# Value projection of a two-layer encoder trunk: two weight units per product

## The chip, the cores and the metric

The program runs on one core of one Trainium2 chip. The metric is the device time of one execution in microseconds (us). An engine is named as the profile names it: PE is TensorE, PEld its weight loads, DVE is VectorE, ACT is ScalarE, POOL is GpSimd and SP is SyncE.

## The reference

A trunk of two layers works on 256 tokens of width 1024, in float32. Each layer is a half-step SwiGLU network, an attention block with two kinds of heads, and a second half-step network, each followed by a layer norm. What matters here is the attention block (cut):

```python
for l in range(DEPTH):                                   # DEPTH = 2
    x = layer_norm(ALPHA * x + 0.5 * swiglu(x, ...))
    h = x @ w_in[l]                                      # 1024 -> 3072 columns
    qa, ka, va, qb, kb, vb = jnp.split(h, cuts, axis=-1) # 512 columns each
    oa = stick_breaking_attention(qa, ka, va)            # 8 heads of 64, causal
    ob = chunked_rel_attention(qb, kb, vb, rel_bias[l])  # 8 heads of 64, softmax in a band
    mixed = jnp.concatenate([head_rmsnorm(oa), head_rmsnorm(ob)], axis=-1)
    x = layer_norm(ALPHA * x + mixed @ w_out[l])
    x = layer_norm(ALPHA * x + 0.5 * swiglu(x, ...))
```

`va` and `vb` are the values. Their projection is the part that is changed.

## The kernel before

**Numbers in two parts.** Every float32 operand of a large product is split into a high part and a low part, and TensorE forms high·high, high·low and low·high into the same accumulator (`three`, the helper that records lines L1172 to L1174). ScalarE makes the high part of a weight (`split_hi`, L438) and VectorE the low part (`split_lo`, L763, or `split_lo_into`, L769). A product can start once the low part is there.

**Units.** Weights come from memory as units of 128 partitions x 2048 values (1 MB). A unit of the input projection holds 256 output columns for all 1024 inputs, that is 8 blocks of 128 inputs (`KC`). There are 12 units in the input projection, numbered 0 to 11 here. Units 0 to 7 are queries and keys, 8 and 9 are the values of the stick-breaking heads (part 0), 10 and 11 those of the banded softmax heads (part 1). Four units of the output projection follow ("W_out 0 to 3"). Raw weights land in three slots. The split weights `w_hi` and `w_lo` have room for four units (places 0 to 3), of which the units of the input projection use places 0 to 2 in turn.

**Order.** Nothing is scheduled at run time. Each engine has a program written out by hand and runs it in that order, and semaphores tie the programs together. TensorE waits on `lo_ready` for the low part of the unit that it needs, on `unit_evac` for a bank whose result has been copied out, and `unit_used` tells ScalarE that a unit's place may be filled again. SyncE loads a raw slot when VectorE is done with the unit in it.

**The value projection.** `rows` takes one unit: x is the stationary operand (128 inputs x 128 tokens), 256 weight columns stream past it. For each of the two token blocks it issues 8 x 3 = 24 products of 256 columns, so that one unit gives both token blocks in the two halves of one PSUM bank. ScalarE copies each unit's bank to `v` (`evacuate`, L607). The function `attention` of TensorE puts pieces of attention work between the halves of the units: `sb_scores` and `sb_sums` for the stick-breaking heads, `ca_scores` and `ca_turn` (scores and transposes of the softmax heads), `values` (weights times v) and `head_means`.

**The other engines at that place.** VectorE's `attention` does, in this order: the softplus of the stick-breaking scores, the low part of units 7, 8 and 9 between them, then the scores of the softmax heads (`scores`: add the bias, maximum, negate), the low part of unit 10, more scores, a softplus, two `normalise`, two more `scores`, and then the low part of unit 11. `ca_turn(0)` waits for the fifth of the `scores` additions.

The products already have the wide form at one other place: `row_products` (through `plain`, L1301) forms units 0 and 1 together, with 512 moving columns out of places 3 and 0.

Of the kernel before, what the change touches and what calls it, by code (L numbers as in the profile page):

```python
# [23 lines left out]
ACT = mybir.ActivationFunctionType  # L24
# [4 lines left out]
P = 128  # L29
# [8 lines left out]
KC = D // P  # L38
# [51 lines left out]
W_OUT_AT = (0, 3, 1, 2)  # L90
# [32 lines left out]
def trunk(nc, x_in, xT_in, stream, ln_gb, mix_g, rel_band, out):  # L123
    ctx = ExitStack()
    with ctx:
# [102 lines left out]
        q_turned = sem("q_turned")  # L228
        wsum_done = sem("wsum_done")
# [196 lines left out]
        def _(act):  # L426
# [33 lines left out]
            def split_hi_at(l, rel):  # L460
                split_hi(l, rel, SLOT[rel], FILLED[rel])

            def w_out_hi(l, i):

                rel = ATT0 + WIN_UNITS + i
                split_hi(l, rel, SLOT[rel], FILLED[rel], into=W_OUT_AT[i], after=ATT0 + (9, 9, 10, 11)[i])

# [126 lines left out]
            def evacuate(l, a):  # L594
# [7 lines left out]
                elif kind == "k":  # L602
                    nc.scalar.activation(kT[:, 4 * part + 2 * half:4 * part + 2 * half + 2, :], two,
                                         ACT.Copy).then_inc(unit_evac, 1)
                else:
                    c0 = 512 * part + 256 * half
                    nc.scalar.activation(v[:, :, c0:c0 + 256], two, ACT.Copy).then_inc(unit_evac, 1)  # L607
# [69 lines left out]
            def attention(l):  # L677
                r = phase(l, 1) - 1
                split_hi_at(l, ATT0 + 2)
# [4 lines left out]
                split_hi_at(l, ATT0 + 3)  # L684
# [5 lines left out]
                split_hi_at(l, ATT0 + 4)  # L690
                for a in range(2, 4):
                    evacuate(l, a)
                    split_hi_at(l, ATT0 + a + 3)
                log_keep(l, 0)
                softplus_hi(l, 0)
                for b in range(4):
# [8 lines left out]
                    split_hi_at(l, ATT0 + 7 + b)  # L705
# [3 lines left out]
                evacuate(l, 8)  # L709
# [3 lines left out]
                split_hi_at(l, ATT0 + 11)  # L713
                softmax_exp(l, 3)
                evacuate(l, 9)
# [7 lines left out]
                evacuate(l, 10)  # L723
                head_rstd(l, 0, 0)
                head_rstd(l, 0, 1)
                w_out_hi(l, 2)
                turned(l, 4)
                evacuate(l, 11)
                turned(l, 5)
                mixed_hi(l, 0, 0)  # L730
                w_out_hi(l, 3)
                square(l, 1, 0)
                mixed_hi(l, 0, 1)
                square(l, 1, 1)
                head_rstd(l, 1, 0)
# [24 lines left out]
        def _(dve):  # L760
# [273 lines left out]
            def split_lo_at(l, rel):  # L1034
                split_lo(l, rel, SLOT[rel])
# [71 lines left out]
            def attention(l):  # L1107
                for rel in range(2, 7):
                    split_lo_at(l, ATT0 + rel)
                softplus(l, 0)  # L1110
                softplus_lo(l, 0)
                for b in range(4):
# [6 lines left out]
                    split_lo_at(l, ATT0 + 7 + b)  # L1119
# [8 lines left out]
                split_lo_at(l, ATT0 + 11)  # L1128
# [10 lines left out]
                mix(l, 0, 0)  # L1139
                w_out_lo(l, 2)  # L1140
                mixed_lo(l, 0, 0)
                mix(l, 0, 1)
# [26 lines left out]
        def _(pe):  # L1169
# [464 lines left out]
```

## Time and profile before

| | |
|---|---|
| median of 3 runs | 986.75 us (986.54 to 987.31) |
| the profiled execution's own time | 986.51 us |
| span of that execution | 984.7 us |
| mean granted TensorE clock | 0.997 |
| PE busy | 965.2 us (98%) in 6744 products |
| PEld busy | 892.4 us (91%) |
| DVE busy | 808.8 us (82%) |
| ACT busy | 559.7 us (57%) |
| POOL busy | 21.1 us (2%) |
| DMA | 184.14 MB, mean 187 GB/s |

The span runs from the first to the last instruction; the execution's own time is 1.8 us longer. A product's length in the trace is modelled and overlaps its neighbours, so its cost is read from the distance between the starts of two products. Two executions of this kernel differ by some tenths of a microsecond.

### The profile page before, as it was taken

The page shows a single profiled execution, that of the slowest core. Times are in us where ns is not written, and L with a number is a line of the kernel's source. Part 1 is how long each engine was busy: PE and PEld are TensorE (multiplying, and loading weights), DVE is VectorE, ACT ScalarE, POOL GpSimd, SP SyncE. Part 2 cuts the span into 40 slices and gives each one's busy share as a digit, 9 for nine tenths or more (in the row PEclk, how much of TensorE's full clock was granted, in tenths as well). Part 3 has the DMA queues.
Part 4 walks back from the last instruction along what each step waited for, and adds up shares of the span by engine and source line. Part 5 has one row for each costly group of instructions (what it writes and reads, how often), then busy time and mean ns, then how long its engine had stood idle before and what let it go on. Part 6 is the DMA issues. An engine that isn't in the chain of part 4 may idle for free.

```text
span 984.7 us, 17315 instructions
## 1 busy us (share of the span) xinstructions
PE 965.2 (98%) x6744; PEld 892.4 (91%) x6744; DVE 808.8 (82%) x882; ACT 559.7 (57%) x611; POOL 21.1 (2%) x53
## 2 busy tenths in 40 slices
PE   6999999999999999999999999999999999999996
PEld 6999999899888999999989999998998889999996
DVE  5998887854888998887889988878469889988875
ACT  4655554557875655554565555544688656555543
POOL 1000000001000000000000000000010000000000
PEclk9999999999999999999999999999999999999998
DMA  8556645653244556454626684544624436645541
GB/s 332 215 207 243 240 171 172 214 214 129 92 162 156 201 202 226 171 215 172 239 80 221 213 298 171 213 172 171 214 87 164 152 155 214 226 169 216 173 154 43
DMA packets 33788, 184.14 MB, mean 187 GB/s; under 512 B 3792, under 2 KB 3792, under 8 KB 18640
## 3 DMA queue, kind: packets, MB, share of 16 engines
q1 hardware_dynamic: 32112, 173.55, 49.3%
q0 software_dynamic: 1488, 9.45, 2.3%
q8 instruction: 31, 0.51, 0.2%
q10 hardware_dynamic: 144, 0.52, 0.1%
q14 instruction: 13, 0.11, 0.0%
HBM read 182.46 MB, written 1.05 MB: 186 GB/s over the span
## 4 chain that ended last, share of the span: by engine, by line
PE 92%; DVE 5%; DMA 1%; ACT 1%; issue 0%; POOL 0%; DVEq 0%; SPq 0%; POOLq 0%
PE bank L1172 28%; PE bank L1173 28%; PE bank L1174 28%; PE bank L1301 7%; PE bank L1230 1%; DVE qT L869 1%; DVE soft_t L1058 1%; DMA raw<-stream 1%; PE bank L1484 1%; DVE xn L888 1%; DVE xT_lo L830 1%; DVE mx L1061 1%; DVE xn L856 1%; DVE w_lo L763 0%; DVE soft_t L1074 0%
## 5 line engine op out<-in xcount | busy, mean ns | idle before, releaser
L1172 PE MATMUL bank<-xT_hi,w_hi 128*128 128x256 f32 x1488 | 421.5, 283 | 0.0
L1174 PE MATMUL bank<-xT_hi,w_lo 128*128 128x256 f32 x1488 | 421.1, 283 | 0.0
L1173 PE MATMUL bank<-xT_lo,w_hi 128*128 128x256 f32 x1488 | 421.0, 283 | 0.0
L763 DVE TENSOR_TENSOR w_lo<-raw,w_hi 128x2048 fp32r<-128x2048 f32 x109 | 249.7, 2291 | 72.2 <-ACT w_hi L438 71.9
L438 ACT ACTIVATE w_hi<-raw 128x2048 fp32r<-128x2048 f32 x122 | 232.9, 1911 | 129.7 <-PE bank L1174 128.3
L1172 PEld LDWEIGHTS bank<-xT_hi,w_hi 128*128 128x128 f32 x1488 | 285.3, 192 | 3.9 <-issue 0.7
L1173 PEld LDWEIGHTS bank<-xT_lo,w_hi 128*128 128x128 f32 x1488 | 285.3, 192 | 3.0
L1174 PEld LDWEIGHTS bank<-xT_hi,w_lo 128*128 128x128 f32 x1488 | 285.3, 192 | 0.0
L1172 PE MATMUL bank<-w_hi,h_hi 128*128 128x512 f32 x284 | 111.4, 392 | 0.0
L1173 PE MATMUL bank<-w_lo,h_hi 128*128 128x512 f32 x284 | 111.4, 392 | 0.0
L1174 PE MATMUL bank<-w_hi,h_lo 128*128 128x512 f32 x284 | 110.5, 389 | 0.0
L509 ACT ACTIVATE scratch<-bank 128x512 f32<-128x512 f32 x41 | 24.5, 598 | 121.1 <-PE bank L1174 120.0
L1172 PE MATMUL bank<-w_hi,xT_hi 128*128 128x256 f32 (+1 forms) x192 | 64.1, 334 | 0.0
L1174 PEld LDWEIGHTS bank<-w_hi,h_lo 128*128 128x128 f32 x284 | 53.4, 188 | 11.7
L807 DVE TENSOR_TENSOR w_lo<-stick_t,w_hi 128x1536 fp32r<-128x1536 f32 x36 | 63.1, 1752 | 0.8 <-ACT w_hi L451 0.8
L1172 PEld LDWEIGHTS bank<-w_hi,h_hi 128*128 128x128 f32 x284 | 53.6, 189 | 9.3
L1173 PEld LDWEIGHTS bank<-w_lo,h_hi 128*128 128x128 f32 x284 | 53.6, 189 | 8.4
L1173 PE MATMUL bank<-w_lo,xT_hi 128*128 128x256 f32 (+1 forms) x192 | 61.1, 318 | 0.0
L1174 PE MATMUL bank<-w_hi,xT_lo 128*128 128x256 f32 (+1 forms) x192 | 61.1, 318 | 0.0
L930 DVE SCALAR_TENSOR_TENSOR soft_t<-scratch,bank 128x512 f32<-128x512 f32 x41 | 28.2, 687 | 36.6 <-PE bank L1174 36.4
L442 ACT ACTIVATE w_hi<-raw 128x1024 fp32r<-128x1024 f32 x36 | 38.2, 1060 | 26.5 <-PE bank L1174 26.5
L451 ACT ACTIVATE w_hi<-stick_t 128x1536 fp32r<-128x1536 f32 x36 | 53.0, 1473 | 0.0
(151 smaller groups left out, 1197.4 us busy)
## 6 DMA issues: line engine op xcount, KB each, us to landing
raw<-stream SPq DMA_DIRECT2D x110, 1024.0 KB, 4.9
raw<-stream SPq DMA_DIRECT2D x108, 512.0 KB, 4.6
lnp<-ln_gb POOLq DMA_DIRECT2D x6, 1024.0 KB, 5.2
band<-rel_band POOLq DMA_DIRECT2D x2, 1024.0 KB, 9.1
xn<-x POOLq DMA_DIRECT2D x1, 1024.0 KB, 7.4
out<-xn SPq DMA_DIRECT2D x4, 256.0 KB, 2.0
qT<-xT SPq DMA_DIRECT2D x1, 512.0 KB, 4.9
qT<-xT ACTq DMA_DIRECT2D x1, 512.0 KB, 5.0
```

Of the source, the lines that this page charges most:

```text
L438: nc.scalar.activation(w_hi[:, at(slot if into is None else into)], raw[:, slot, :], ACT.Copy).then_inc(hi_ready, 1)
L442: nc.scalar.activation(w_hi[:, at(1, seven(0, 2))], raw[:, 1, 512:1536], ACT.Copy).then_inc(hi_part, 1)
L451: nc.scalar.activation(w_hi[:, at(1, seven(4, 3))], wsum[:, 1024:2560], ACT.Copy).then_inc(hi_ready, 1)
L509: nc.scalar.activation(sg, bank[0][:, :], ACT.Silu).then_inc(silu_done, 1)
L763: nc.vector.tensor_tensor(w_lo[:, at(slot)], raw[:, slot, :], w_hi[:, at(slot)].bitcast(F32), ALU.subtract).then_inc(lo_ready, 1)
L807: nc.vector.tensor_tensor(w_lo[:, c], wsum[:, 1024:2560], w_hi[:, c].bitcast(F32), ALU.subtract).then_inc(lo_ready, 1)
L830: nc.vector.tensor_tensor(xT_lo[:, part[0], part[1]], bank[g][:, :].rearrange("p (c t) -> p c t", c=4), xT_hi[:, part[0], part[1]].bitcast ...
L930: nc.vector.scalar_tensor_tensor(out=h_pair, in0=sg.rearrange(four, c=2, b=2), scalar=0.5, in1=source[:, :].rearrange(four, c=2, b=2), op0 ...
L1172: nc.tensor.matmul(o, w[0], x[0], start=start, stop=False, skip_group_check=again)
L1173: nc.tensor.matmul(o, w[0], x[1], start=False, stop=False, skip_group_check=again)
L1174: return nc.tensor.matmul(o, w[1], x[0], start=False, stop=stop, skip_group_check=again)
L1301: return nc.tensor.matmul(o, w, x, start=start, stop=stop, skip_group_check=True)
```

## The change

Units 8 and 9 are now formed together, and so are 10 and 11. A product streams 512 columns, 256 out of each of two weight places that lie 4096 values apart in the tile; a token block fills one PSUM bank. `value_rows` (new) replaces `rows`: for each part and each token block it issues 8 x 3 products of 512 columns, in two halves of 12. Each pair needs both its units split before its first product. ScalarE copies one token block of 512 columns at a time (`evacuate_v`, new), and the semaphore `v_block` tells it that the first block of a pair is done. `values` waits for both token blocks of its part.

To have the two units of a pair in places that one access pattern reaches, the units get other places (`W_IN_AT`), and the waits on a free place follow (`W_IN_AFTER`). Two units of W_out swap places, and the splits of W_out 2 and 3 move behind other work on ScalarE and VectorE.

```diff
-W_OUT_AT = (0, 3, 1, 2)
+W_OUT_AT = (0, 3, 2, 1)
+W_IN_AT = (3, 0, 2, 0, 1, 3, 2, 1, 0, 3, 2, 1)
+W_IN_AFTER = {5: 1, 6: 2, 7: 4, 8: 3, 9: 5, 10: 6, 11: 7}
...
+            def evacuate_v(l, part, tb):
+
+                act.wait_ge(*((unit_used, used(l, ATT0 + 9 + 2 * part)) if tb else (v_block, 2 * l + part + 1)))
+                nc.scalar.activation(v[:, tb, 512 * part:512 * part + 512], bank[tb][:, :],
+                                     ACT.Copy).then_inc(unit_evac, 1)
...
-            def rows(l, rel, slot, out_bank, halves=(0, 1)):
-
-                pe.wait_ge(lo_ready, split(l, rel))
-                for tb in halves:
-                    for kc in range(KC):
-                        w = slice(kc * 256, (kc + 1) * 256)
-                        t = slice(tb * P, (tb + 1) * P)
-                        last = three(out_bank[:, tb * 256:(tb + 1) * 256], (xT_hi[:, kc, t], xT_lo[:, kc, t]),
-                                     (w_hi[:, at(slot, w)], w_lo[:, at(slot, w)]), kc == 0, kc == KC - 1)
-                if halves[-1] == 1:
-                    last.then_inc(unit_used, 1)
+            def value_rows(l, part, tb, half):
+
+                a = 8 + 2 * part
+                if half == 0:
+                    pe.wait_ge(unit_evac, l * WIN_UNITS + (a + tb - 1))
+                    pe.wait_ge(lo_ready, split(l, ATT0 + a + 1))
+                t = slice(tb * P, (tb + 1) * P)
+                c0 = UW if part == 0 else 0
+                w = [tile[:, :].rearrange("p (s c) -> p s c", s=2)[:, :, c0:c0 + UW] for tile in (w_hi, w_lo)]
+                o = bank[tb][:, :].rearrange("p (s c) -> p s c", s=2)
+                for kc in range(4 * half, 4 * half + 4):
+                    c = slice(kc * 256, (kc + 1) * 256)
+                    last = three(o, (xT_hi[:, kc, t], xT_lo[:, kc, t]), (w[0][:, :, c], w[1][:, :, c]),
+                                 kc == 0, kc == KC - 1)
+                if half == 1:
+                    last.then_inc(*((unit_used, 2) if tb else (v_block, 1)))
...
                 if part == 0:
                     pe.wait_ge(wm_done, l * 6 + (4, 6)[i])
-                    pe.wait_ge(unit_evac, l * WIN_UNITS + (9 + i))
+                    pe.wait_ge(unit_evac, l * WIN_UNITS + 10)
                 else:
                     pe.wait_ge(pt_done, l * 6 + (5, 6)[i])
-                    pe.wait_ge(unit_evac, l * WIN_UNITS + (11 + i))
+                    pe.wait_ge(unit_evac, l * WIN_UNITS + 12)
...
-                for b in range(4):
+                for b in range(3):
                     w_in(l, 5 + b, (0,))
                     sb_sums(l, b)
-                    if b == 3:
-                        ca_scores(l, 0)
                     w_in(l, 5 + b, (1,))
-                    if b == 2:
-                        sb_scores(l, 4)
+                sb_scores(l, 4)
+                value_rows(l, 0, 0, 0)
+                sb_sums(l, 3)
+                ca_scores(l, 0)
+                value_rows(l, 0, 0, 1)
                 ca_scores(l, 2)
-                w_in(l, 9, (0,))
+                value_rows(l, 0, 1, 0)
                 sb_sums(l, 4)
                 ca_scores(l, 4)
-                w_in(l, 9, (1,))
+                value_rows(l, 0, 1, 1)
                 sb_sums(l, 5)
                 ca_turn(l, 0)
-                w_in(l, 10, (0,))
+                value_rows(l, 1, 0, 0)
                 values(l, 0, 0)
                 values(l, 0, 1)
                 ca_turn(l, 1)
-                w_in(l, 10, (1,))
+                value_rows(l, 1, 0, 1)
                 head_means(l, 0)
                 ca_turn(l, 2)
-                w_in(l, 11, (0,))
+                value_rows(l, 1, 1, 0)
                 ca_turn(l, 3)
                 ca_turn(l, 4)
-                w_in(l, 11, (1,))
+                value_rows(l, 1, 1, 1)
                 ca_turn(l, 5)
                 values(l, 1, 0)
```

On ScalarE and VectorE the places of the splits of units 2 to 11 in the program stay; only where they write changes.

The first place is on TensorE, layer 0, where the value projection begins, behind `sb_scores(4)` (`qT,kT`). Names in brackets are the semaphores waited for. Before:

```order
L1301 MATMUL bank2<-qT,kT 128x256 [waits w_done]
L1301 MATMUL bank3<-qT,kT 128x256
L1301 MATMUL bank2<-qT,kT 128x256
L1301 MATMUL bank3<-qT,kT 128x256
L1172 MATMUL bank0<-w_hi,xT_hi 128x256 [waits lo_ready,unit_evac]
```

With the change:

```order
L1317 MATMUL bank2<-qT,kT 128x256 [waits w_done]
L1317 MATMUL bank3<-qT,kT 128x256
L1317 MATMUL bank2<-qT,kT 128x256
L1317 MATMUL bank3<-qT,kT 128x256
L1183 MATMUL bank0<-w_hi,xT_hi 128x512 [waits lo_ready,unit_evac]
```

The first product stands at the same place; its wait on `lo_ready` asked for unit 8 and now asks for unit 9.

The second place is on TensorE too, where part 1 begins, behind the first transpose of the softmax heads (`table,soft_t`). Before:

```order
L1301 MATMUL bank3<-hl_lo,neg_r 128x2x128
L1484 MATMUL bank6<-table,soft_t 128x128 [waits sa_done,pn_done]
L1484 MATMUL bank6<-table,soft_t 128x128 x3
L1172 MATMUL bank0<-w_hi,xT_hi 128x256 [waits lo_ready,unit_evac]
L1173 MATMUL bank0<-w_lo,xT_hi 128x256
```

With the change:

```order
L1317 MATMUL bank3<-hl_lo,neg_r 128x2x128
L1500 MATMUL bank6<-table,soft_t 128x128 [waits sa_done,pn_done]
L1500 MATMUL bank6<-table,soft_t 128x128 x3
L1183 MATMUL bank0<-w_hi,xT_hi 128x512 [waits lo_ready,unit_evac]
L1184 MATMUL bank0<-w_lo,xT_hi 128x512
```

Here the wait on `lo_ready` asked for unit 10 and now asks for unit 11.

The third place is on ScalarE at the end of the attention block. `v` is the copy of the second token block (before: of unit 11), `soft_t` the last copies of transposes, `xT_hi` the high part of the mixed heads, `ez<-bank0` and `ez<-bank1` the squares of the softmax heads. Before:

```order
L438 ACTIVATE w_hi<-raw 128x2048 [waits unit_used,raw_ready2]
L667 ACTIVATE soft_t<-bank6 128x2x256 [waits x_done]
L607 ACTIVATE v<-bank1 128x2x256 [waits unit_used]
L667 ACTIVATE soft_t<-bank7 128x2x256 [waits x_done]
L675 ACTIVATE xT_hi<-qT 128x512 [waits mix_done,unit_used]
L438 ACTIVATE w_hi<-raw 128x2048 [waits unit_used,raw_ready1]
L653 ACTIVATE ez<-bank0 128x512 [waits mix_done,o_done]
L675 ACTIVATE xT_hi<-qT 128x512 [waits mix_done,unit_used]
L653 ACTIVATE ez<-bank1 128x512 [waits mix_done,o_done]
L659 ACTIVATE ez<-bank2,eps 128x512 [waits ss_done]
```

With the change:

```order
L678 ACTIVATE soft_t<-bank6 128x2x256 [waits x_done]
L617 ACTIVATE v<-bank1 128x512 [waits unit_used]
L678 ACTIVATE soft_t<-bank7 128x2x256 [waits x_done]
L686 ACTIVATE xT_hi<-qT 128x512 [waits mix_done,unit_used]
L444 ACTIVATE w_hi<-raw 128x2048 [waits unit_used,raw_ready2]
L664 ACTIVATE ez<-bank0 128x512 [waits mix_done,o_done]
L686 ACTIVATE xT_hi<-qT 128x512 [waits mix_done,unit_used]
L664 ACTIVATE ez<-bank1 128x512 [waits mix_done,o_done]
L444 ACTIVATE w_hi<-raw 128x2048 [waits unit_used,raw_ready1]
L670 ACTIVATE ez<-bank2,eps 128x512 [waits ss_done]
```

Of the two splits (`w_hi<-raw`) that of W_out 2 now stands four instructions later and that of W_out 3 three.

## Rows read from the trace of the kernel before

**Rows 1.** The chain that ended last, of the page: shares of the span.

```profile
PE 92%; DVE 5%; DMA 1%; ACT 1%; issue 0%; POOL 0%; DVEq 0%; SPq 0%; POOLq 0%
```

**Rows 2.** Busy time by stage, value stage of both layers: length, engines' busy us, clock, DMA.

```profile
246.03:286.32 40.29, 39.36 (x330) 35.47 (x328) 35.26 (x51) 33.01 (x65) 2.04 (x5) 1.00 0.39 132
730.20:770.50 40.30, 39.37 (x331) 35.47 (x329) 35.27 (x51) 33.06 (x65) 2.04 (x5) 1.00 0.36 132
```

**Rows 3.** TensorE's waits over the whole span: us in total, times, longest us.

```profile
PE bank L1484 <- DVE soft_t L1058: 1.9, 2, 0.9
```

**Rows 4.** Timeline of PE, 512- and 256-column products: start us, length us, instruction.

```profile
200.30 0.39 PE L1301 MATMUL bank<-w_hi,xT_hi 128*128 128x512 f32 x1
...
203.50 1.98 PE L1301 MATMUL bank<-w_hi,xT_lo 128*128 128x512 f32 x8
205.31 0.28 PE L1172 MATMUL bank<-xT_hi,w_hi 128*128 128x256 f32 x1
...
208.06 0.29 PE L1174 MATMUL bank<-xT_hi,w_lo 128*128 128x256 f32 x1
```

**Rows 5.** Timeline of PE in layer 0's value stage, starts of its pieces.

```profile
246.03 0.39 PE L1172 MATMUL bank<-w_hi,xT_hi 128*128 128x256 f32 x1
...
249.80 1.16 PE L1301 MATMUL bank<-kT,qT 64*128 64x128 f32 x16
250.89 0.39 PE L1172 MATMUL bank<-w_hi,xT_hi 128*128 128x256 f32 x1
...
264.61 0.63 PE L1484 MATMUL bank<-table,soft_t 128*128 128x128 f32 x4 [0.93 <-DVE soft_t L1058]
264.99 0.36 PE L1172 MATMUL bank<-w_hi,xT_hi 128*128 128x256 f32 x1
...
276.28 0.36 PE L1172 MATMUL bank<-w_hi,xT_hi 128*128 128x256 f32 x1
```

**Rows 6.** Timeline of DVE there: low parts of units 9 and 11, work between.

```profile
245.38 2.29 DVE L763 TENSOR_TENSOR w_lo<-raw,w_hi 128x2048 fp32r<-128x2048 f32 x1 [1.59 <-ACT w_hi L438]
...
251.08 0.69 DVE L1058 TENSOR_TENSOR soft_t<-bank,band 128x512 f32<-128x512 f32 x1 [0.32 <-PE bank L1301]
...
261.31 0.69 DVE L1047 TENSOR_TENSOR sp_lo<-stick_t,sp_hi 128x512 fp32r<-128x512 f32 x1 [1.27 <-ACT sp_hi L628]
...
263.79 0.68 DVE L1058 TENSOR_TENSOR soft_t<-bank,band 128x512 f32<-128x512 f32 x1
...
267.00 2.28 DVE L763 TENSOR_TENSOR w_lo<-raw,w_hi 128x2048 fp32r<-128x2048 f32 x1
```

**Rows 7.** Timeline of ACT: high parts of 9 and 11, last copy to v, first head root.

```profile
243.45 1.90 ACT L438 ACTIVATE w_hi<-raw 128x2048 fp32r<-128x2048 f32 x1
...
262.64 1.91 ACT L438 ACTIVATE w_hi<-raw 128x2048 fp32r<-128x2048 f32 x1
...
283.19 0.60 ACT L607 ACTIVATE v<-bank 128x512 f32<-128x512 f32 x1 [1.72 <-PE bank L1174]
...
290.45 0.69 ACT L659 ACTIVATE ez<-bank,eps 128x512 f32<-128x512 f32 x1 [1.40 <-PE bank L1301]
```

**Rows 8.** Timeline of PE, from the last transpose to the output projection.

```profile
282.99 0.60 PE L1484 MATMUL bank<-table,soft_t 128*128 128x128 f32 x4
283.52 2.87 PE L1301 MATMUL bank<-soft_t,v 128*64 128x256 f32 x32
286.32 0.50 PE L1172 MATMUL bank<-w_hi,xT_hi 128*128 128x512 f32 x1
...
289.39 1.88 PE L1301 MATMUL bank<-ez,table 128*128 128x512 f32 x4
```

**Rows 9.** Timeline of PE at the start of the program.

```profile
9.06 2.05 PE L1301 MATMUL bank<-xT_hi,w_hi 128*128 128x256 f32 x8 [9.06 <-ACT w_hi L747]
...
14.02 1.12 PE L1301 MATMUL bank<-xT_hi,w_lo 128*128 128x256 f32 x8
14.97 2.08 PE L1301 MATMUL bank<-xT_lo,w_hi 128*128 128x256 f32 x16
```

More of the change, by code:

```diff
@@ L228, in trunk @@
         q_turned = sem("q_turned")
+        v_block = sem("v_block")
         wsum_done = sem("wsum_done")
@@ L458, in split_second_hi, with w_in_hi @@
                     nc.scalar.activation(w_hi[:, at(into, c)], raw[:, 1, c], ACT.Copy).then_inc(done, 1)
-            def split_hi_at(l, rel):
-                split_hi(l, rel, SLOT[rel], FILLED[rel])
+            def w_in_hi(l, a):
+                split_hi(l, ATT0 + a, SLOT[ATT0 + a], FILLED[ATT0 + a], into=W_IN_AT[a],
+                         after=ATT0 + W_IN_AFTER.get(a, a - 3))
             def w_out_hi(l, i):
                 rel = ATT0 + WIN_UNITS + i
-                split_hi(l, rel, SLOT[rel], FILLED[rel], into=W_OUT_AT[i], after=ATT0 + (9, 9, 10, 11)[i])
+                split_hi(l, rel, SLOT[rel], FILLED[rel], into=W_OUT_AT[i], after=ATT0 + (9, 9, 11, 11)[i])
             def x_hi(count, g):
@@ L601, in evacuate @@
                                          ACT.Copy, scale=QSCALE).then_inc(unit_evac, 1)
-                elif kind == "k":
+                else:
                     nc.scalar.activation(kT[:, 4 * part + 2 * half:4 * part + 2 * half + 2, :], two,
                                          ACT.Copy).then_inc(unit_evac, 1)
-                else:
-                    c0 = 512 * part + 256 * half
-                    nc.scalar.activation(v[:, :, c0:c0 + 256], two, ACT.Copy).then_inc(unit_evac, 1)
+            def evacuate_v(l, part, tb):
+                act.wait_ge(*((unit_used, used(l, ATT0 + 9 + 2 * part)) if tb else (v_block, 2 * l + part + 1)))
+                nc.scalar.activation(v[:, tb, 512 * part:512 * part + 512], bank[tb][:, :],
+                                     ACT.Copy).then_inc(unit_evac, 1)
             def log_keep(l, b):
@@ L708, in attention @@
                 log_keep(l, 5)
-                evacuate(l, 8)
+                evacuate_v(l, 0, 0)
                 softplus_hi(l, 5)
@@ L712, in attention @@
                 weights(l, 4)
-                split_hi_at(l, ATT0 + 11)
+                w_in_hi(l, 11)
                 softmax_exp(l, 3)
-                evacuate(l, 9)
+                evacuate_v(l, 0, 1)
                 weights(l, 5)
@@ L734, in attention @@
                 square(l, 1, 1)
+                w_out_hi(l, 3)
                 head_rstd(l, 1, 0)
@@ L1107, in attention @@
             def attention(l):
-                for rel in range(2, 7):
-                    split_lo_at(l, ATT0 + rel)
+                for a in range(2, 7):
+                    w_in_lo(l, a)
                 softplus(l, 0)
@@ L1139, in attention @@
                 mix(l, 0, 0)
+                mix(l, 0, 1)
+                mixed_lo(l, 0, 0)
                 w_out_lo(l, 2)
-                mixed_lo(l, 0, 0)
-                mix(l, 0, 1)
                 mixed_lo(l, 0, 1)
@@ L1490, in w_in @@
                     pe.wait_ge(unit_evac, l * WIN_UNITS + (a - 1))
-                f = rows if W_IN[a][0] == "v" else columns
-                f(l, ATT0 + a, SLOT[ATT0 + a], bank[a % 2], halves)
+                columns(l, ATT0 + a, W_IN_AT[a], bank[a % 2], halves)
             def attention(l):
```

25 lines of the change are left out of this document (12 added, 13 removed).

## Prediction

> **What bounds the kernel now.** The chain that ended last comes first: 92% of it is TensorE [rows 1]. So a shorter program for TensorE shortens the time, provided that TensorE never has to wait for it. The busy times by stage say how close the others are: in the 40.29 us of the value stage TensorE works 39.36 us, VectorE 35.26 and ScalarE 33.01, with the clock granted in full, and the second layer shows the same to 0.02 us [rows 2]. I therefore work out layer 0 and count it twice. VectorE and ScalarE have hardly any slack there, so the order in which they deliver matters more than their sums. TensorE's waits over the whole span give the one place where it shows: 0.9 us per layer before the first transpose of the softmax heads, behind a VectorE addition [rows 3]. What is left to read is the timeline: when each split of units 9 and 11 ends [rows 6], and when TensorE would ask for it [rows 5].
>
> **What a wide product saves.** The distance of starts is the price. From the product at 200.30 to the one at 205.31 there are 22 steps of 512 columns, 0.2277 us each; from 205.31 to 208.06 there are 23 steps of 256 columns, 0.1196 us each [rows 4]. The wide ones are `row_products`, which already takes its 512 columns out of two weight places with x stationary, so this is the very form that is added. Half a unit was 24 x 0.1196 = 2.87 us and becomes 12 x 0.2277 = 2.73 us: 0.14 us less. There are eight halves per layer, 1.12 us, and 2.25 us in both layers. That the second weight place adds nothing is in the row; bounds for the step are 0 (no gain) and 0.2 us per half.
>
> The Trainium skill (TensorE: Matmul & The Clock Gate, section Back-to-back issue gap) puts the isolated gap at the full clock at columns / 2.4 plus 2.5 ns. By that the merged product would save only the 2.5 ns, an estimated 0.24 us per layer instead of 1.12. The row disagrees (11.5 ns saved per product), and the row decides.
>
> **The first pair is asked for too early.** Before, TensorE reached the first product of the value stage at 246.03 and needed unit 8 [rows 5]. Now it needs unit 9 at the same moment. VectorE's low part of unit 9 runs from 245.38 for 2.29 us, to 247.67 [rows 6]. It stands where it stood in VectorE's program, and its start is set by the high part at 243.45 [rows 7], which ScalarE reached in its own order: the row names no idle time before it, so the earlier free place that the new table allows brings it nothing. From an addition's end on VectorE (263.79 + 0.68 = 264.47) to TensorE's start behind it (264.61) it takes 0.14 us [rows 5, 6]. So TensorE starts at 247.81 and pauses 1.78 us. Bounds: 1.6 (hand-over at nothing) and 2.0.
>
> Queued behind that wait on TensorE are `sb_sums(3)` and `ca_scores(0)`. The latter ended at 250.89, 4.86 us after the stage's first product [rows 5]; now 247.81 + 4.86 - 0.14 = 252.53, 1.64 us later. VectorE waits for it: its scores began at 251.08 after 0.32 us of idling for TensorE [rows 6].
>
> **The second pair is asked for far too early.** From that start to the end of the low part of unit 11 VectorE has a fixed chain: 251.08 to 267.00 + 2.28 = 269.28, 18.20 us with one wait in it, 1.27 us for ScalarE, which itself hangs on VectorE's softplus [rows 6]. Moved by 1.64 it ends at 270.92. The high part of unit 11, at 262.64 [rows 7], is long there, and its free place isn't what holds it. Before, TensorE needed unit 11 only at 276.28; what stood at 264.99, right behind the first transpose, was unit 10 [rows 5]. Now that place needs unit 11. TensorE starts there at 270.92 + 0.14 = 271.06, which is 6.07 us later than before. The transpose in front still waits for VectorE's addition and goes at 264.61 + 1.64 = 266.25 for 0.38, so the pause itself is 266.63 to 271.06, 4.43 us.
>
> **Can it be given back?** From 264.99 to the end of the attention block TensorE had no wait that the view of its waits lists [rows 3]; it simply works on. Everything behind the pause is TensorE's own work, and the others follow TensorE there. The four halves of part 1 are shorter by 4 x 0.14 = 0.56. Two small things differ at the end. `values` of part 1 used to start at 283.52 while ScalarE was still copying the last unit, which it did from 283.19 for 0.60 [rows 7, 8]; now all heads need both token blocks, so it starts 283.79 + 0.14 - 283.52 = 0.41 us later (bounds 0 and 0.8, if the copy stands behind a transpose's copy). And the first 12 products of the output projection took 289.39 - 286.32 = 3.07 us instead of 2.73 [rows 8], partly for a mix of heads that VectorE will now have finished; I take 0.2 back (bounds 0 and 0.34). The moved splits of W_out 2 and 3 cost nothing as long as ScalarE's idle time covers them: one split more, 1.91 us, now stands between the last copy and the first head root, which waited 1.40 us for TensorE [rows 7]. Without that cover the roots would come 0.5 us late, the upper bound. The other table entries only permit earlier writes, and no row shows a split that waited for its place in this stretch.
>
> **The sum.** Per layer 6.07 - 0.56 + 0.41 - 0.20 = 5.72 us (the first part's savings are inside the 6.07: they shorten TensorE's way to a wait). Two layers: 11.44. The profiled execution took 986.51, 0.24 under the median, so 997.95 and by the median 998.2 us. Slower by 1.2%; a measurement of this kernel can tell about 0.2% from no change.
>
> **Rivals.** (1) *The splits are there in time*, and only the saving is left: 986.75 - 2.25 = 984.5, faster. For it speaks that four weight places in place of three let ScalarE begin earlier. It decides if the low part of unit 11 ends by about 265, when TensorE is through with the transpose. Against it: VectorE would have to do it 4 us before its turn, and the unit's place in its program is unchanged. 5 in 100.
>
> (2) *The pause costs the clock as well.* At the start of the program, after 9.06 us without a product, the first 24 products of 256 columns took until 14.02, 4.96 us in place of 2.87, and the next eight 0.95 [rows 9]. If a pause of 4.43 us with only four transposes before it brings that back, each layer pays up to 2.09 us more: 1000.3 with one layer, 1002.4 with both. The full clock in the value stage [rows 2] was granted with no pause over 0.9 us [rows 3], so no row here says which. 25 in 100. The Trainium skill (TensorE: Matmul & The Clock Gate, section Why this matters for your kernels) says that a pause between bursts of products can return the engine to its half clock; no stretch of this trace with a pause of that length inside the program shows whether it does.
>
> (3) *The first pause isn't passed on.* VectorE's chain has 1.27 us of waiting in it, and if the 1.64 us vanish there, the low part of unit 11 ends at 269.28 as before. Then each layer costs 5.72 - 1.64 = 4.08: 994.9. Against it: the wait hangs on VectorE's own result, so it moves along. 12 in 100.
>
> **How the numbers follow.** The forecast, 998.2, has 55 in 100, with its own range 996.5 to 999.5 from the bounds of the small terms. Rivals 2, 3 and 1 have 25, 12 and 5. The last 3 are for pauses so short that they cancel the saving, within 0.2%. The range reaches from just under rival 3 to just over rival 2, 994.5 to 1002.6. Faster 0.05, same 0.03, slower 0.92.
>
> **What would show it.** In the profile after: a wait of the first 512-column product on the low part of unit 9 of 1.8 us, and one of about 4.4 us behind the first transpose on the low part of unit 11, each twice, both put down to VectorE's split; starts of the new products 0.228 us apart; everything from there to the end of the block 5 to 6 us late; no new wait before the output projection. Wrong it would be if a split stood earlier in time than the trace of before has it, if the clock falls after the longer pause, or if VectorE, kept waiting for TensorE, makes the output projection wait too.

## The result, and the profile after

| | before | after |
|---|---|---|
| median of 5 runs | 986.74 us | 1004.15 us |
| lowest to highest | 986.54 to 987.31 | 1001.92 to 1004.42 |
| profiled execution | 986.51 (span 984.7) | 1004.37 (span 1002.6) |
| mean granted clock of TensorE | 0.997 | 0.990 |

The change makes the kernel slower: ratio 1.017, 95% interval 1.0159 to 1.0181. The forecast was 998.2 with a range up to 1002.6, so the direction was right and the size was not: about 6 us are missing from the sum, and the time lies outside the range. The table gives the first hint of where they are. The mean clock is lower by 0.007 over the span, and 0.007 of 1000 us is 7 us of engine clock that was not granted, though part of that fell while TensorE waited anyway.

The chain that ended last, which was 92% TensorE [rows 1], now has more of VectorE in it:

```profile
PE 88%; DVE 8%; ACT 2%; issue 1%; DMA 1%; POOL 0%; DVEq 0%; SPq 0%; POOLq 0%; ACTq 0%
```

TensorE's waits (us in total, times, longest us) show where. Before, the only wait in the value stage was the one behind the softmax addition [rows 3].

```profile
PE bank L1183 <- DVE w_lo L780: 11.8, 4, 4.2
...
PE bank L1500 <- DVE soft_t L1069: 2.5, 2, 1.3
...
PE bank L1317 <- ACT v L617: 0.7, 2, 0.3
```

Four waits for a low part, two per layer, together 11.8 us, and the longest 4.2: these are the two pauses that were forecast. The timeline of TensorE (start us, length us, instruction, idle time in brackets) gives their places. It holds the start of the program, then layer 0 from the first wide product to the output projection, then the same places of layer 1 (cut; where a line stands at the end of the stretch that was asked for, its count holds only the products inside that stretch):

```profile
14.69 2.08 PE L1317 MATMUL bank<-xT_lo,w_hi 128*128 128x256 f32 x16
...
247.52 0.47 PE L1183 MATMUL bank<-w_hi,xT_hi 128*128 128x512 f32 x1 [1.72 <-DVE w_lo L780]
...
252.22 0.51 PE L1183 MATMUL bank<-w_hi,xT_hi 128*128 128x512 f32 x1
...
265.93 0.63 PE L1500 MATMUL bank<-table,soft_t 128*128 128x128 f32 x4 [1.26 <-DVE soft_t L1069]
270.75 0.77 PE L1183 MATMUL bank<-w_hi,xT_hi 128*128 128x512 f32 x1 [4.19 <-DVE w_lo L780]
271.31 0.63 PE L1184 MATMUL bank<-w_lo,xT_hi 128*128 128x512 f32 x1
271.73 0.63 PE L1185 MATMUL bank<-w_hi,xT_lo 128*128 128x512 f32 x1
...
275.97 1.35 PE L1317 MATMUL bank<-stick_t,v 128*64 128x256 f32 x12
...
291.48 2.84 PE L1317 MATMUL bank<-soft_t,v 128*64 128x256 f32 x32 [0.34 <-ACT v L617]
294.25 0.50 PE L1183 MATMUL bank<-w_hi,xT_hi 128*128 128x512 f32 x1
...
297.12 1.02 PE L1317 MATMUL bank<-ez,table 128*128 128x512 f32 x2
...
739.69 0.55 PE L1183 MATMUL bank<-w_hi,xT_hi 128*128 128x512 f32 x1 [1.72 <-DVE w_lo L780]
...
744.10 0.40 PE L1317 MATMUL bank<-sp_hi,neg_r 128*128 128x512 f32 x1
...
764.51 0.76 PE L1183 MATMUL bank<-w_hi,xT_hi 128*128 128x512 f32 x1 [4.18 <-DVE w_lo L780]
...
769.90 1.49 PE L1317 MATMUL bank<-stick_t,v 128*64 128x256 f32 x10
...
788.55 0.50 PE L1183 MATMUL bank<-w_hi,xT_hi 128*128 128x512 f32 x1
```

The reader is to see three things. The pauses are where they were forecast, and as long: 1.72 and 4.19 us from the modelled end of the product before, which is 1.79 and 4.44 us by distances of starts, in which the forecast had 1.78 and 4.43. Behind the second one the products are 0.43 us apart (271.31 to 271.73) where 512 columns took 0.2277 us before [rows 4]; twelve of them last from 270.75 to 275.97, 5.22 us instead of the 2.73 of the forecast. And in layer 1 the twelve products behind the *first*, shorter pause are long as well: 739.69 to 744.10, 4.41 us.

The windows say why. The columns are the stretch in us, its length, the busy time of the five engines (TensorE, its weight load, VectorE, ScalarE, GpSimd, each with its number of instructions), the granted clock, the DMA share and GB/s:

```profile
266.00:268.00 2.00, 0.56 (x4) 0.32 (x4) 1.93 (x4) 2.00 (x7) 0.02 (x1) 1.00 0.01 4
268.00:270.00 2.00, 0.00 (x0) 0.00 (x0) 1.97 (x3) 2.00 (x5) 0.39 (x1) 0.72 0.00 0
270.00:272.00 2.00, 1.25 (x3) 1.10 (x4) 1.97 (x5) 1.58 (x5) 0.00 (x0) 0.50 0.12 16
272.00:274.00 2.00, 2.00 (x6) 1.54 (x6) 0.76 (x2) 0.00 (x0) 0.00 (x0) 0.50 0.85 332
274.00:276.00 2.00, 2.00 (x8) 1.24 (x6) 0.00 (x0) 0.00 (x0) 0.00 (x0) 0.57 0.44 180
...
740.00:742.00 2.00, 2.00 (x6) 1.57 (x5) 0.73 (x2) 1.05 (x2) 0.41 (x1) 0.50 0.03 8
...
768.00:770.00 2.00, 2.00 (x7) 1.10 (x7) 0.00 (x0) 0.00 (x0) 0.00 (x0) 0.50 0.30 127
770.00:772.00 2.00, 2.00 (x20) 1.64 (x22) 0.00 (x0) 0.14 (x1) 0.00 (x0) 0.84 0.03 8
```

In the value stage of before the clock was granted in full throughout [rows 2]. Now it falls from 1.00 to 0.50, the lower of its two levels (1.2 of 2.4 GHz), while TensorE waits in the second pause, and stays there well into the products behind the wait. In the first pause of layer 1 it falls only as the products have begun again: they start at 739.69, and the clock is still 0.97 from 739 to 740. Behind the second pause of layer 1 the low clock reaches even past the twelve products, into the value products of the heads (0.84 in 770 to 772).

VectorE's part of the forecast can be read from its timeline:

```profile
245.08 2.29 DVE L780 TENSOR_TENSOR w_lo<-raw,w_hi 128x2048 fp32r<-128x2048 f32 x1 [1.59 <-ACT w_hi L444]
...
252.40 0.69 DVE L1069 TENSOR_TENSOR soft_t<-bank,band 128x512 f32<-128x512 f32 x1 [1.95 <-PE bank L1317]
...
268.32 2.28 DVE L780 TENSOR_TENSOR w_lo<-raw,w_hi 128x2048 fp32r<-128x2048 f32 x1
```

The low part of unit 9 stands at 245.08, 0.30 us ahead of before [rows 6]. Nearly all of that comes from the start of the program, which this execution was through 0.28 us sooner (14.69 against 14.97 [rows 9]). With 0.30 added, every place can be laid beside the forecast.

### The profile page after: what moved, and what is told of

Read it like the earlier page. It is cut to its first block, busy times and chain, and to the rows that moved or that the text cites. A ratio compares the mean times of both kernels' runs of the same rounds, so it can differ in the third digit from the quotient of the medians.

```text
span 1002.6 us, 16931 instructions
## 1 busy us (share of the span) xinstructions
PE 969.9 (97%) x6552; PEld 886.4 (88%) x6552; DVE 808.8 (81%) x882; ACT 560.2 (56%) x611; POOL 21.0 (2%) x53
## 4 chain that ended last, share of the span: by engine, by line
PE 88%; DVE 8%; ACT 2%; issue 1%; DMA 1%; POOL 0%; DVEq 0%; SPq 0%; POOLq 0%; ACTq 0%
PE bank L1183 27%; PE bank L1184 26%; PE bank L1185 26%; PE bank L1317 7%; DVE w_lo L780 2%; ACT w_hi L444 1%; DVE mx L1072 1%; PE bank L1246 1%; DVE soft_t L1069 1%; DVE qT L880 1%; DMA raw<-stream 1%; DVE xn L899 1%; DVE xT_lo L841 1%; DVE xn L867 1%; PE bank L1500 0%
## 5 line engine op out<-in xcount | busy, mean ns | idle before, releaser
L774 DVE TENSOR_TENSOR w_lo<-raw,w_hi 128x2048 fp32r<-128x2048 f32 x89 | 203.9, 2291 | 44.2 <-ACT w_hi L444 43.9
L780 DVE TENSOR_TENSOR w_lo<-raw,w_hi 128x2048 fp32r<-128x2048 f32 x30 | 68.7, 2289 | 30.5 <-ACT w_hi L444 30.5
L1183 PE MATMUL bank<-w_hi,xT_hi 128*128 128x512 f32 x128 | 55.2, 431 | 11.8 <-DVE w_lo L780 11.8
L1184 PE MATMUL bank<-w_lo,xT_hi 128*128 128x512 f32 x128 | 52.6, 411 | 0.0
```

Of the source, the lines that this page charges most:

```text
L774: nc.vector.tensor_tensor(w_lo[:, at(slot)], raw[:, slot, :], w_hi[:, at(slot)].bitcast(F32), ALU.subtract).then_inc(lo_ready, 1)
L780: nc.vector.tensor_tensor(w_lo[:, at(into)], raw[:, slot, :], w_hi[:, at(into)].bitcast(F32), ALU.subtract).then_inc(lo_ready, 1)
L1183: nc.tensor.matmul(o, w[0], x[0], start=start, stop=False, skip_group_check=again)
L1184: nc.tensor.matmul(o, w[0], x[1], start=False, stop=False, skip_group_check=again)
```

## The experiments

The theory to test is that the clock, and nothing else, makes the missing 6 us; its main rival is that something in the new order keeps TensorE slow behind the pause (weights, the merged product itself). Two further questions followed: what each pair costs by itself, and whether the change has any use once nobody waits. The runs of before beside all of them had a median of 986.61 to 986.65 us.

**1. Both pauses filled with idle products.** TensorE multiplies x with x, while it would otherwise wait, into a bank that is overwritten later; nothing reads what these products leave. The wait on `w_done` ahead of the sixteen adds no idle time in the trace.

```diff
+            def filler(o, count):
+                for i in range(count):
+                    plain(o[:, :].rearrange("p (c t) -> p c t", c=2), xT_hi[:, i % KC, 0:P], xT_hi[:, 0:2, :],
+                          start=i == 0, stop=i == count - 1)
...
+                filler(bank[6], 6)
                 value_rows(l, 0, 0, 0)
...
+                pe.wait_ge(w_done, l * 6 + 4)
+                filler(bank[4], 16)
                 value_rows(l, 1, 0, 0)
```

> The changed kernel, with idle products of 512 columns put into the two pauses of each layer: 6 into bank 6 before the first product of the value stage, 16 into bank 4 behind the first transpose. Both banks are overwritten later, so nothing that is computed changes; the waits on the splits of units 9 and 11 stay. Theory A (each pause lets TensorE's clock fall to its half level, which is the 6 us that the sum lacks): the clock reads full throughout, the first twelve products of part 1 take 2.8 us in place of 5.2, and the time is 998.2 within 0.8. Theory B (those products are slow by themselves, for weights that VectorE has only just written while transfers run): still 5.2 us for the twelve, 1004 within 1.

Measured: 998.29 us (998.12 to 998.90), ratio 1.0122 (1.0105 to 1.0139), mean clock 0.998 to 0.999. Its timeline of TensorE around the second pause of layer 0:

```profile
266.71 3.92 PE L1322 MATMUL bank<-xT_hi 128*128 128x512 f32 x16
271.14 0.47 PE L1183 MATMUL bank<-w_hi,xT_hi 128*128 128x512 f32 x1 [0.51 <-DVE w_lo L780]
271.44 0.40 PE L1184 MATMUL bank<-w_lo,xT_hi 128*128 128x512 f32 x1
...
274.07 2.87 PE L1322 MATMUL bank<-stick_t,v 128*64 128x256 f32 x32
```

The twelve products take 2.93 us (271.14 to 274.07) and TensorE comes to them no earlier than in the changed kernel: only the clock differs. More work on TensorE makes the kernel 5.9 us faster. In the value stages of both layers every window of 2 us had the clock at 0.99 or above. So the low clock is shown to be the missing 6 us, and the time that the prediction's sum gave, 998.2, is what the changed kernel takes when the clock holds.

**2 to 4. Which pair costs what.** A constant in `value_rows`, `evacuate_v` and `values` lets the units of a part be taken one by one again, 256 columns each out of its own weight place, with the waits that go with them. The first kernel keeps part 0 wide, the second part 1, the third none, so that the other places and the other order of splits stand alone.

```diff
+WIDE = (True, False)        # second kernel (False, True), third (False, False)
...
             def value_rows(l, part, tb, half):
...
+                if not WIDE[part]:
+                    if half == 0:
+                        pe.wait_ge(unit_evac, l * WIN_UNITS + (a + tb - 1))
+                        pe.wait_ge(lo_ready, split(l, ATT0 + a + tb))
...
```

> The changed kernel with units 10 and 11 formed one by one as before, so that only the first pair is wide. Only the pause for unit 9 (1.7 us) is left. Theory A: VectorE's scores start 1.6 us late and carry it to the first transpose, so 1.6 us per layer, 990.0, and up to 1.7 more in each layer where the clock falls at that pause, 990.0 to 993.4. Theory B: 990.0, as the slow products were in part 1.

> The changed kernel with units 8 and 9 formed one by one as before, so that only the second pair is wide. The pause for unit 9 is gone; the one for unit 11 stays, 4.4 us, and TensorE reaches and leaves it 1.6 us earlier. Theories A and B alike: 4.1 us per layer for the pause less what the wide products save, and 2.4 us for the slow products, 999.8 within 1. They differ in the clock's row: A has it at half for the slow ones and no others.

> The changed kernel with all four value units formed one by one: the other places, the other order of splits of the output projection and the later free places alone. Theory A and B: 986.7 within 0.5, since no split comes earlier or later than before at the places where TensorE waits. A rival: the moved splits of the output projection cost up to 0.5 us per layer, 987.7.

| | us | ratio to before | TensorE's waits for a low part | mean clock |
|---|---|---|---|---|
| part 0 wide | 989.98 | 1.0039 (1.0025 to 1.0053) | 2, together 3.4 | 0.997 to 0.998 |
| part 1 wide | 999.31 | 1.0133 (1.0116 to 1.0150) | 2, together 8.4 | 0.991 |
| none wide | 986.45 | 0.9998 (0.9988 to 1.0007) | none | 0.997 to 0.999 |

The other places and the other order of splits cost and bring nothing by themselves. The first pair costs 3.4 us, which is its two pauses; the second costs 12.7, of which its two pauses are 8.4 and the clock most of the rest: in the profile with part 1 wide the twelve products behind the pause took 4.55 us in layer 0 (269.42 to 273.97) and 5.32 in layer 1 (759.27 to 764.59), where experiment 1 had 2.93, together 4.0 us more.

**5 and 6. One pause filled.** The first kernel keeps only the six idle products of the first pause, the second only the sixteen of the second.

```diff
 # in the fifth kernel
+                filler(bank[6], 6)
                 value_rows(l, 0, 0, 0)
...
 # in the sixth kernel
+                pe.wait_ge(w_done, l * 6 + 4)
+                filler(bank[4], 16)
                 value_rows(l, 1, 0, 0)
```

> The changed kernel with idle products only in the first pause of each layer (6 of 512 columns into bank 6, overwritten later); the second pause stays as it is. In the profile of the changed kernel the clock also fell at the first pause, in layer 1 alone. Theory A1 (the first pause is part of what costs the clock): 1.7 us less than the changed kernel, 1002.5, and no stretch at half clock before part 1. Theory A2 (only the second pause does it as a rule, and what was seen in layer 1 is rare): no difference, 1003.5 to 1004.2. The first pause alone, in the kernel with one wide pair, showed no low clock.

> The changed kernel with idle products in the second pause of each layer alone; the first pause, 1.7 us, stays empty. Theory A (only the long pause, 4.2 us with four transposes before it, lowers the clock; the one fall that the profile of the changed kernel shows at a first pause is an effect of something else): 998.3 us as with both pauses filled, granted clock 0.998. Theory B (the short pause lowers it too, in some layers): one or two falls of about 1.7 us each, 1000.0 to 1001.7 us, granted clock 0.994 to 0.996, and the twelve products behind the first pause take about 4.4 us instead of 2.73 in a layer where it falls.

With the first filled: 1003.42 us (1002.50 to 1004.34), ratio 1.0168 (1.0152 to 1.0183), clock 0.991, and the half clock only behind the second pauses. That is 0.7 us under the changed kernel with overlapping runs, so by itself it tells nothing about the first pause. It is 5.1 us over the kernel with both filled (998.29), most of it by the falls behind the second pauses: in its profile the twelve products there took 5.39 us in layer 0 and 4.83 in layer 1, against 2.93.

With the second filled: 999.76 us (997.78 to 1000.52), ratio 1.0125 (1.0110 to 1.0141). Its profiled execution, 1000.52, has these windows behind the first pause of layer 0 and of layer 1:

```profile
248.00:250.00 2.00, 2.00 (x7) 1.52 (x6) 0.73 (x2) 0.63 (x1) 0.41 (x1) 0.50 0.00 0
...
740.00:742.00 2.00, 2.00 (x6) 1.51 (x6) 0.69 (x1) 0.63 (x1) 0.20 (x1) 0.50 0.00 0
```

and the twelve products take 4.42 us (247.13 to 251.55) in layer 0 and 4.43 in layer 1. So theory B of this run holds: the clock can fall at a pause of 1.73 us too, at 1.6 us a time (2.82 for the same products in layer 0 of the changed kernel, 247.52 to 250.34). It does not always. The run of 997.78 us had a clock of 0.998 and is as fast as with both pauses filled, the runs of 1000.34 and 1000.52 had 0.996 and 0.995, and the fourth, 999.18, had 0.998. With part 0 alone wide, the same pause of 1.72 us was followed by twelve products in 2.83 us:

```profile
247.79 0.47 PE L1190 MATMUL bank<-w_hi,xT_hi 128*128 128x512 f32 x1 [1.72 <-DVE w_lo L787]
...
250.62 0.39 PE L1337 MATMUL bank<-sp_hi,neg_r 128*128 128x512 f32 x1
```

**7. The splits earlier.** If the pauses are the cost, the cure is to have the low parts of units 9 and 11 done in time. ScalarE's and VectorE's splits move ahead of the softplus work that stands before them.

```diff
                 for b in range(4):            # ScalarE
...
+                        if b == 2:
+                            w_in_hi(l, 9)
...
-                    w_in_hi(l, 7 + b)
+                    if b != 2:
+                        w_in_hi(l, 7 + b)
...
                 evacuate_v(l, 0, 0)
+                w_in_hi(l, 11)
                 softplus_hi(l, 5)
                 softmax_exp(l, 2)
                 weights(l, 4)
-                w_in_hi(l, 11)
...
                 softplus(l, 5)                # VectorE; unit 9 moved as above
+                w_in_lo(l, 11)
                 softplus_lo(l, 5)
...
                 scores(l, 5)
-                w_in_lo(l, 11)
```

> The changed kernel with the splits of units 9 and 11 done earlier: ScalarE makes the high part of unit 9 ahead of the fourth softplus split and that of unit 11 in its wait for the sixth softplus, and VectorE makes each low part right behind the softplus there. TensorE's order is that of the changed kernel. Theory A: both pauses go and with them the low clock; the low part of unit 11 puts 0.8 us before the scores that the first transpose waits for, and the copies cost 0.2 more than the four shorter halves of part 1 give back nothing of, so 0.4 us per layer over the kernel before: 987.5 within 0.8. A rival: VectorE's later softplus split of unit 9's place delays the sums and a pause of 1 us stays per layer: 989.5.

Measured: 992.29 us (992.10 to 995.63), ratio 1.0067 (1.0053 to 1.0080): 12 us better than the changed kernel, and still slower than before. Neither theory gave that time; the rival, by which a split of VectorE delays the sums, came nearer, but the pause it put at 1 us is longer and the one of the softmax has grown as well. Timeline of TensorE in layer 0:

```profile
264.67 0.50 PE L1323 MATMUL bank<-sp_hi,neg_r 128*128 128x512 f32 x1 [1.40 <-DVE sp_lo L1061]
...
267.22 0.81 PE L1506 MATMUL bank<-table,soft_t 128*128 128x128 f32 x4 [1.57 <-DVE soft_t L1072]
267.68 0.77 PE L1189 MATMUL bank<-w_hi,xT_hi 128*128 128x512 f32 x1
268.26 0.63 PE L1190 MATMUL bank<-w_lo,xT_hi 128*128 128x512 f32 x1
...
272.12 1.14 PE L1323 MATMUL bank<-stick_t,v 128*64 128x256 f32 x10
```

No wait for a low part is left, but two others stand close together, a new one of 1.40 us for the softplus of block 5 and, behind it, the old one for the softmax, now 1.57 us instead of 0.93. The twelve products after them run at half clock (4.44 us). In layer 1 the same two waits (1.37 and 1.58 us) did not lower it (2.94 us). The mean clock was 0.997 in this execution, with the one fall, and 0.991 to 0.994 in the four others. That suggests more falls in those, but two of them took no longer (992.18 and 992.29 against 992.10), so it is not shown.

**8 and 9. Products in front of the transpose.** To the seventh kernel is added that TensorE's first products of part 1 move ahead of the transpose that waits for the softmax; the ninth kernel is the same with all units narrow.

```diff
                 sb_sums(l, 5)
-                ca_turn(l, 0)
                 value_rows(l, 1, 0, 0)
+                ca_turn(l, 0)
                 values(l, 0, 0)
```

> As the one with the earlier splits, and TensorE forms the first half of part 1 ahead of the first transpose of the softmax heads, so that it has work while VectorE adds the scores. Theory A: the old wait of 0.9 us per layer goes too, 1.3 us per layer are gained on the kernel before: 984.0 within 0.8. A rival: the sums of the last softplus wait for the low part of unit 11 by as much as is gained: 986.5.

> The same order and the same earlier splits, but all four value units are formed one by one in 256 columns, as before. It tells the wide product's own worth from that of the order. Theory: the order alone gains 0.9 us per layer, 985.0; the wide products add 0.2 to 0.5 us per layer beyond it, since the halves of part 0 end in a wait either way. A rival: the wide products are worth their full 1.1 us per layer once nothing waits, then this one is at 986.2.

Measured: 985.87 us (11 runs, 985.54 to 986.38), ratio 0.9992 (0.9983 to 1.0001), and narrow 986.96 (11 runs, 986.46 to 987.51), ratio 1.0002 (0.9993 to 1.0011). The clock holds in both (0.997 to 0.999). Both missed by about 2 us what was expected of them, because the wait for the softplus of block 5 remains (1.4 us per layer, and 1.1 in the narrow kernel). The rival of the eighth, 986.5 by sums that wait behind the low part of unit 11, came nearer in time and in cause. Wide products against narrow ones in the same order are worth 1.1 us, half of the 2.25 that the spacing of starts gives, of which the wide kernel gives back 0.6 us in longer waits for the softplus and 0.7 in waits of the last value products for ScalarE's copy of v, both layers together.

Where that wait comes from is seen by laying three engines side by side. GpSimd's timeline of the eighth kernel has the mask select of block 3, and then that of block 5:

```profile
250.12 0.41 POOL L402 TENSOR_SCALAR_AFFINE_SELECT stick_t<-stick_t 128x256 f32<-128x256 f32 x1 [1.31 <-ACT stick_t L644]
259.56 2.40 POOL L402 TENSOR_SCALAR_AFFINE_SELECT stick_t<-stick_t 128x256 f32<-128x256 f32 x1 [9.04 <-DVE stick_t L1054]
```

and VectorE's has the low part of unit 11, now ahead of the softplus:

```profile
259.41 2.29 DVE L783 TENSOR_TENSOR w_lo<-raw,w_hi 128x2048 fp32r<-128x2048 f32 x1
262.66 0.69 DVE L1061 TENSOR_TENSOR sp_lo<-stick_t,sp_hi 128x512 fp32r<-128x512 f32 x1 [0.96 <-ACT sp_hi L639]
```

The select of block 5 takes 2.40 us instead of the 0.41 of the other, and ends 0.26 us after the split. The softplus needs the select, and TensorE needs the softplus.

**10. The split behind the softplus.** If the split holds the select up, it has to start after it.

```diff
                 softplus(l, 5)
-                w_in_lo(l, 11)
                 softplus_lo(l, 5)
+                w_in_lo(l, 11)
                 normalise(l, 0)
```

> The kernel early_order (985.87 us) with VectorE's low part of unit 11 moved behind the softplus low part of sums 5. Theory A (GpSimd's mask select is held by VectorE's two-input split when the two run at once): with the softplus part first, nothing of VectorE runs beside the select, which takes 0.41 us again instead of 2.40; the softplus low part then starts near 260.8 instead of 262.66, sums 5 on TensorE stops waiting (1.37 us before), and TensorE waits instead for the low part of unit 11, which ends near 263.7, against 262.9 at which it is asked for: about 0.9 to 1.0 us. Net 0.4 us per layer: 985.0 us. Theory B (the select is long for a reason of its own at that place, such as its own start-up or ScalarE's work beside it): it stays at 2.4 us, the softplus part stays at 262.66, the split behind it ends near 265.6, and TensorE waits 1.4 us and then another 1.5: 989 us, with a chance of a fall of the clock on top.

Measured: 985.75 us (12 runs, 984.61 to 986.27), ratio 0.9988 (0.9979 to 0.9997). GpSimd's timeline:

```profile
260.51 0.41 POOL L402 TENSOR_SCALAR_AFFINE_SELECT stick_t<-stick_t 128x256 f32<-128x256 f32 x1 [9.04 <-DVE stick_t L1054]
263.22 1.56 POOL L402 TENSOR_SCALAR_AFFINE_SELECT stick_t<-stick_t 128x256 f32<-128x256 f32 x1 [2.29 <-ACT stick_t L644]
```

VectorE's timeline has the softplus first and the split behind it:

```profile
261.62 0.69 DVE L1061 TENSOR_TENSOR sp_lo<-stick_t,sp_hi 128x512 fp32r<-128x512 f32 x1 [1.27 <-ACT sp_hi L639]
262.23 2.28 DVE L783 TENSOR_TENSOR w_lo<-raw,w_hi 128x2048 fp32r<-128x2048 f32 x1
```

and TensorE's has the first product of part 1:

```profile
264.66 0.47 PE L1189 MATMUL bank<-w_hi,xT_hi 128*128 128x512 f32 x1 [1.01 <-ACT v L617]
```

Theory A holds. The select of block 5 is back at 0.41 us, and the *next* select, which now falls into the split (262.23 to 264.51), takes 1.56 us and ends at 264.78, again 0.27 us after the split. TensorE no longer waits for the softplus, but 1.01 us in front of part 1. The wait is put down to ScalarE's copy of v, but the low part of unit 11 ends at 264.51 as well, so both are last. The first product of part 1 comes 0.47 us sooner than in the eighth kernel, which had it at 264.21, once the later start of this execution is taken off (15.35 against 14.43 for the 16 products of `xT_lo`). At the transpose behind these products 0.39 us of it are left (267.49 against 266.96), 0.8 us in two layers. The two profiled executions show it: their spans, 984.0 and 983.9 us, differ by 0.8 once the starts are taken off. Of this the medians show only 0.12, and the two intervals overlap. In the profiles the start of the program, 0.92 us later here, hides it; whether it does so in the other runs is not on record, and stays open. This version is the fastest of the study: 0.1% under before (its interval is below 1) and 1.8% under the changed kernel.

## Why the prediction was wrong, step by step

Places of layer 0 of the changed kernel, with the 0.30 us of its earlier start added:

| step of the prediction | forecast | measured |
|---|---|---|
| first wide product waits for unit 9 | starts 247.81 | 247.82 |
| VectorE's scores come later by 1.64 | 252.72 | 252.70 |
| low part of unit 11 starts | 268.64 | 268.62 |
| first product of part 1 | 271.06, 6.07 late | 271.05, 6.06 late |
| its twelve products | 2.73 us | 5.22 us |
| W_out's first product, against before | 5.92 late | 8.23 late (294.55 against 286.32 [rows 8]) |
| old wait of the output projection | 0.20 back | 0.20 back (8.03 late at 297.42 against 289.39) |

**The pauses were right.** From the first wait to the first product of part 1 every place was hit to within 0.03 us. The chain by which the first pause is passed on held: VectorE's scores waited for `ca_scores(0)`, its 18.20 us did not shrink, and the low part of unit 11 moved along. Rival 3 is out by this, and rival 1 by the four waits.

**The small terms were right.** The 2.73 us of the forecast are twelve times the distance of two products and leave out the hand-over to the next kind of product; at full clock the same twelve took 2.93 us (experiment 1). So the low clock cost 5.22 - 2.93 = 2.29 us here. 8.23 less 6.06 and less these 2.29 leaves -0.12, where shorter halves and the later values were to give -0.15. The layer without the clock thus costs 8.03 - 2.29 = 5.74 us against 5.72, and experiment 1 puts the kernel at 998.29 against 998.2.

**The step that failed: "Everything behind the pause is TensorE's own work".** It counted that work at the price of the full clock. The clock term stood apart as rival 2, with a chance of 25 in 100 and a top of 2.09 us per layer, and the central sum carried it at nothing. It decided the result. The rows show three stretches at half clock in the profiled execution: 2.29 us lost behind the second pause of layer 0, 1.59 behind the *first* pause of layer 1 (4.41 against 2.82 for the same products in layer 0), and 2.46 + 0.37 behind its second (5.39 - 2.93 for 764.51 to 769.90, and 769.90 to 788.55 takes 18.65 us where layer 0 took 18.28 from 275.97 to 294.25). Together 6.7 us. With 2 x 5.74 that is 18.2, less 0.30 for the earlier start 17.9; the two executions differ by 1004.37 - 986.51 = 17.86. The 5.9 us of experiment 1 are a difference of medians; what the falls cost differs from run to run.

Rival 2 was mis-sized in two ways. Its price came from the start of the program [rows 9], where the products reached their full pace before all 24 were through; behind the second pauses of the changed kernel it was 2.3 and 2.8 us. And it was tied to the long pause alone, while a pause of 1.72 us also lowered the clock in some executions, which is why even its 1002.4 us was too little.

**What could have been read.** The trace of before had exactly one long pause of TensorE, the 9.06 us at its start, and behind it slow products (24 in 4.96 us in place of 2.87 [rows 9]), although the granted clock is recorded as 1.00 there. The full clock of the value stage [rows 2] spoke only for stages without pauses. The one row that bore on the question spoke for the rival. The Trainium skill (TensorE: Matmul & The Clock Gate, section Why this matters for your kernels), which says that an idle gap between bursts of products can bring back the half clock, was cited there and given no weight of its own; the windows of after agree with it, 1.00 to 0.50 in a pause of 4.19 us.

**What a wide product saves** was nearly right: half a unit of part 1 took 2.84 and 2.93 us wide (experiment 1) and 2.96 and 3.05 narrow (experiment 2), 0.12 us less where 0.14 were forecast. By the kernels it is 1.1 us, not 2.25, since TensorE reaches its next wait sooner (experiments 8 and 9).

## What to carry to other kernels

A wait that a change puts in front of TensorE can have two prices: the wait, and the half clock on the products behind it. Here the second was 1.6 to 2.8 us a time, and where a long pause cannot be avoided, idle products in it gave 5.9 us back. Merging two products makes the first need the last of both inputs, so the supply has to move ahead by a whole unit; look in the program of the engine that delivers for what stands before the later input, and count that chain, before counting the saving.

## What the runs showed that was not expected

- *VectorE's split holds up GpSimd's select.* `TENSOR_SCALAR_AFFINE_SELECT` over 128 x 256 takes 0.41 us alone, 2.40 and 1.56 us when a split of VectorE (2.29 us, two inputs in SBUF) had started before it, and it ended 0.26 to 0.27 us after the split each time (experiments 8 and 10). The other way round, an instruction of VectorE's `normalise`, 0.69 us alone, took 0.91 when it began 0.04 us after a select (264.29 and 264.25 in experiment 8). The Trainium skill (SBUF — State Buffer, section Who interferes with whom) says that a VectorE instruction with two SBUF inputs contends with a GpSimd instruction that reads SBUF, and that the port pair they share is an exclusive lock; these rows agree.
- *The clock falls sometimes at a pause of 1.72 us.* It did in layer 1 of the changed kernel and in both layers of experiment 6, and not in layer 0 of the changed kernel nor in the profile with part 0 alone wide, with the same products ahead of it. What decides is open.
- *The start of a program varies.* The sixteen first `xT_lo` products began at 14.69 in the profile of after and at 14.97 in that of before, and between 14.28 and 15.65 in all the profiles of this study. A difference of a few tenths of a us between two profiled executions needs this subtracted first.
